# A hybrid mLSTM and attention layer: order of first loads, place of conv and output weights, gates inside the conv, lane order

### What is the reference?

```python
# per batch element: x (2048, 1024), ctx (256, 1024); one layer
sh_a, sc_a, g_a, sh_f, sc_f, g_f = split(silu(c) @ w_ada + b_ada, 6)      # ctx: the same of c_ctx
hx = rmsnorm(x, norm_mix) * (1 + sc_a) + sh_a                             # hc likewise, of ctx
qk, v_m, o_m, gates, q_a, k_a, v_a = split(h @ w_in)                      # h = hc, hx
q_m, k_m = split(silu(dwconv3(qk)))                                       # 4 heads of 128
hm = mlstm forward + mlstm backward (q_m, k_m, v_m, gates), started from the states of ctx
y_m = headnorm(hm) * gain * sigmoid(o_m)
y_a = softmax attention of rope(q_a), rope(k_a), |i-j| <= 128, all of ctx, sink logit   # 8 / 2 heads of 64
x = x + g_a * (concat(y_m, y_a) @ w_out)
a, val = split((rmsnorm(x, norm_ffn) * (1 + sc_f) + sh_f) @ w_up)         # 2816 each
x = x + g_f * ((gelu(dwconv3(a)) * val) @ w_down)
return rmsnorm(x, final_norm)
```

### What was edited?

The first loads are put in another order: `wkvg` and `wqa` right behind the two sixths of `w_ada` on GpSimd's queue, x and the rope table behind more of `w_ada`. The weights of the q and k conv get 8 buffers in place of a ring of 4; the first four (k) lie where q will be written, so the q pieces come behind all k pieces, and the last four are loaded behind the first quarters of the rest of `w_ada`. The gates and the spread of `g_a` become lanes of the first stage. The output weights become eight buffers, four over the value weights `wv` and four over `wo`, each half loaded when its projections are done; four are scaled by `g_a` in the attention stage, four in the mLSTM stage. The projections of v and o may run further ahead of the attention (8 and 6 tiles, before 3 and 3). The scheduler breaks ties in favour of the lane that has stood longest, and requests can carry a rank and a slack of their own; the ConvGLU's down projection gets a slack of 1.5. The second norm's split between ScalarE and VectorE goes from 3 to 5 to 4 to 4. Some durations that the scheduler assumes are changed.

```diff
 # scheduler
-        return max(self.efree[rq.eng], t + 0.06)
+        return max(self.efree[rq.eng], t + 0.06 + rq.slack)
-                c = (t + s[0], s[0])
+                c = (t + s[0] + s[2].rank, s[3])          # s[3]: the step at which the lane last moved
 # first loads
+    kb.dma("pool", wkvg[:], wkvg_d, writes=["wkvg"], kbytes=1114)
+    kb.dma("pool", wqa[:], wqa_d, writes=["wqa"], kbytes=2048)
-    xgate = {0: [W0[4]], 1: [W0[6]], 2: [W0[7]], 3: [W0[0]], 4: [W0[2]]}
+    xgate = {0: [W0[7]], 1: [W0[0]], 2: [W0[2]]}
-        yield Req("sp", [W0[6]])
-        kb.dma("sp", ropet[:], rope_d, reads=[W0[6]], writes=["ropet"], kbytes=1024)
-        yield Req("pool", [W0[7]])
-        kb.dma("pool", wkvg[:], wkvg_d, reads=[W0[7]], writes=["wkvg"], kbytes=1114)
+        yield Req("sp", [W0[1]])
+        kb.dma("sp", ropet[:], rope_d, reads=[W0[1]], writes=["ropet"], kbytes=1024)
+        yield Req("pool")
-        yield Req("pool", [W0[2]])
-        kb.dma("pool", wqa[:], wqa_d, reads=[W0[2]], writes=["wqa"], kbytes=2048)
 # conv weights
-    NWQ = 4
-    wq = [kb.sb("wq%d" % i, [128, KC, 128], BF16, blk(12 + i)) for i in range(NWQ)]
+    NWQ = 8
+    wq = [kb.sb("wq%d" % i, [128, KC, 128], BF16, QK_AT + 2048 * i if i < 4 else blk(8 + i)) for i in range(NWQ)]
-        for j in JORD:
-            yield Req("pool", [W0[3]], rings=[R_wq])
+        for n, j in enumerate(JORD):
+            yield Req("pool", [W0[3]] if n < 4 else [], rings=[R_wq], when=lambda: n < 4 or "rest" in kb.made)
-        yield Req("pe", hs, banks=1, when=lambda: j in wq_of, rings=[R_acc])
+        yield Req("pe", hs, banks=1, when=lambda: j in wq_of and (j >= 4 or len(kmm) == 4 * NG + 4), rings=[R_acc], rank=1.5)
 # gates and spread, before behind kb.run(sig), with the same operations
+    def gates():
+        yield Req("act", GS + ["esink"], when=lambda: all(("kv", ti) in kb.made for ti in range(NTT)))
...
+    sig.append((-0.3, gates()))
+    sig.append((0.0, spread(2, gabc, "gabc", diag, "diag")))
+    kb.run(sig)
 # attention stage
-        yield Req("pe", hk_ + ["wv"], banks=1, when=lambda: ti <= prog["v"] + 3)
+        yield Req("pe", hk_ + ["wv"], banks=1, when=lambda: ti <= prog["fin"] + 8, rank=0.1)
-        yield Req("pe", hk_ + ["wo"], banks=1, rings=[R_rt], when=lambda: t <= prog["fin"] + 3)
+        yield Req("pe", hk_ + ["wo"], banks=1, rings=[R_rt], when=lambda: t <= prog["fin"] + 6)
-    wout = kb.sb("wout", [128, KC, D], BF16, R_AT)
+    wout = [kb.sb("wout%d" % k, [128, D], BF16, (R2 + 2048 * k) if k < 4 else (R0 + 2048 * (k - 4))) for k in range(KC)]
     def load_wout():
-        for k2 in range(4):
-            yield Req("pool", when=lambda: len(pdone) == NTT + NT)
...
+        for k in range(KC):
+            yield Req("pool", when=lambda: len([1 for x in pdone if isinstance(x, tuple) == (k >= 4)]) == (NT if k >= 4 else NTT))
+            kb.dma("pool", wout[k][:], wout_d[:, k, :], writes=["wout%d" % k], kbytes=512)
+    def scale_wout(ks):
+        for k in ks:
+            yield Req("dve", ["wout%d" % k, ("gabc", 0), ("gabc", 1)], slack=2.0)
...
 # mLSTM stage
+    PAT2 = ["act", "dve"] * 4
-    st = [(0.2, load_xb())]
+    st = [(0.2, load_xb()), (-0.5, scale_wout(range(4, KC)))]
 # ConvGLU
-            yield Req("pe", banks=1, when=lambda: all((c, g) in g_done for c in range(c0_, c1_) for g in gs)
+            yield Req("pe", [(gt_of[c], g) for c in range(c0_, c1_) if c in gt_of for g in gs], banks=1, slack=1.5,
```

More of the change, by code:

```diff
@@ L49, with __init__ @@
 class Req:
-    def __init__(self, eng, needs=(), banks=0, rings=(), when=None):
+    def __init__(self, eng, needs=(), banks=0, rings=(), when=None, slack=0.0, rank=0.0):
         self.eng = eng
@@ L57, in __init__ @@
         self.when = when
+        self.slack = slack
+        self.rank = rank
 class KB:
@@ L213, in dma @@
         s = max(self.efree[q], self.dma_free[q])
-        rate = 300.0 if s > 50.0 else 220.0 if q == "pool" else 120.0
+        rate = 300.0 if s > 50.0 else 210.0 if q == "pool" else 110.0
         self.dma_free[q] = s + kbytes / rate
@@ L287, in run @@
             if rq is not None:
-                live.append([rank, g, rq])
+                live.append([rank, g, rq, 0])
+        step = 0
         while live:
@@ L304, in run @@
                 s[2] = rq
+                step += 1
+                s[3] = step
     def build(self):
@@ L545, in pow_op @@
     def pow_op(src, dst, n, skey, dkey):
-        kb.op("pool", lambda e: e.tensor_scalar(dst, src, EPS, None, ALU.add), reads=[skey], writes=[dkey], dur=0.15)
-        kb.op("pool", lambda e: e.tensor_tensor(dst, dst, nhalf[:, 0:n], ALU.pow), reads=[dkey, "nhalf"], writes=[dkey], dur=0.15)
+        kb.op("pool", lambda e: e.tensor_scalar(dst, src, EPS, None, ALU.add), reads=[skey], writes=[dkey], dur=0.23)
+        kb.op("pool", lambda e: e.tensor_tensor(dst, dst, nhalf[:, 0:n], ALU.pow), reads=[dkey, "nhalf"], writes=[dkey], dur=0.47 + 0.15 * n)
     def rstd_op(si):
@@ L701, in kvg_tile @@
         lhs, hk_ = hx_of(ti)
-        yield Req("pe", hk_ + ["wkvg", "gbb", "ropet", "identb"], banks=1)
+        yield Req("pe", hk_ + ["wkvg", "gbb", "ropet", "identb"], banks=1, rank=0.3)
         b = kb.take()
@@ L727, in qa_tile @@
         lhs, hk_ = hx_of(t + NCT)
-        yield Req("pe", hk_ + ["wqa", "ropet", "identb"], banks=1)
+        yield Req("pe", hk_ + ["wqa", "ropet", "identb"], banks=1, rank=0.6)
         b = kb.take()
@@ L774, in build @@
     for i in range(2):
-        sig.append((0.3, lane(range(i, NTT, 2), kvg_tile, i)))
-        sig.append((0.6, lane(range(i, NT, 2), qa_tile, i)))
+        sig.append((0.0, lane(range(i, NTT, 2), kvg_tile, i)))
+        sig.append((0.0, lane(range(i, NT, 2), qa_tile, i)))
     qT = kb.sb("qT", [128, 4, L], BF16, QK_AT)
@@ L782, in build @@
     wo = kb.sb("wo", [128, KC, 512], BF16, R0)
+    gabc = kb.sb("gabc", [128, D], F32, GAB_AT)
+    assert R4 + 3328 + 4096 <= ARENA
+    diag = kb.sb("diag", [128, D], F32, R4 + 3328)
     NAD = 3
@@ L822, in build @@
     left = {j: sum(1 for p in pieces if p[0] == j) for j in JORD}
+    kmm = set()
     def conv_lane():
@@ L844, in conv_piece @@
         mm8(b, lambda k: wb[:, k, :], lambda k: src[:, k, i0:i1], i1 - i0, [w] + hs)
-        left[j] -= 1
-        if left[j] == 0:
-            R_wq.give(w)
+        if j >= 4:
+            kmm.add((j, g))
         yield Req("act", [PS(b), "qkcw"])
@@ L893, in ada_rest @@
             yield from ada_quarter(*QUARTERS[n])
+            if n >= 3:
+                kb.made.add("rest")
     def ada_last():
@@ L904, in build @@
     for i in range(5):
-        sig.append((1.5, conv_lane()))
+        sig.append((0.0, conv_lane()))
     for i in range(NAD):
@@ L908, in build @@
     sig.append((0.3, ada_last()))
-    kb.run(sig)
-    kb.op("dve", lambda e: e.tensor_scalar(gainh[:], gainh[:], 0.5, None, ALU.mult), reads=["gainh"], writes=["gainh"], dur=0.5)
     def spread(q, dst, dkey, diag, gkey):
@@ L934, in build @@
     GS = [("gsb", ti) for ti in range(NTT)]
[L935 to L956, removed]
+    def gates():
+        yield Req("act", GS + ["esink"], when=lambda: all(("kv", ti) in kb.made for ti in range(NTT)))
+        for d_ in range(2):
+            kb.op("act", lambda e, d_=d_: e.activation(lfs[:, :, d_, :], gview[:, :, 1 + 2 * d_, :], AF.Exp, scale=-1.0),
+                  reads=GS, writes=[("lfs", d_)], dur=0.3 + 1.3 * (1 - d_))
+        kb.op("act", lambda e: e.activation(lfs[:], lfs[:], AF.Ln, bias=1.0), reads=[("lfs", 0), ("lfs", 1)], writes=[("lfs", 0), ("lfs", 1)], dur=0.35)
+        kb.op("act", lambda e: e.activation(esink[:], esink[:], AF.Exp), reads=["esink"], writes=["esink"])
+        yield Req("pe", [("lfs", 0)], banks=1)
+        bg = kb.take()
+        def mmg(e):
+            e.matmul(ps1(bg)[:, 0:72], cstf[:, tU, :], lfs[:, :, 0, :], start=True, stop=True)
+            e.matmul(ps1(bg)[:, 72:144], cstf[:, tL, :], lfs[:, :, 1, :], start=True, stop=True)
+            return e.matmul(ps1(bg)[:, 144:288], cstf[:, tO, :], lfs[:], start=True, stop=True)
+        kb.op("pe", mmg, reads=["cstf", ("lfs", 0), ("lfs", 1)], writes=[PS(bg)], dur=0.6)
+        yield Req("act", [PS(bg)])
+        for d_ in range(2):
+            cum = ps1(bg)[:, 72 * d_:72 * (d_ + 1)].rearrange("p (t h) -> p t h", h=4)
+            kb.op("act", lambda e, d_=d_, cum=cum: e.activation(gd[:, 0, :, d_, :], cum, AF.Exp, bias=-LNK),
+                  reads=[PS(bg)], writes=[("gd", 0, d_)], dur=0.25)
+        kb.op("act", lambda e: e.activation(gd[:, 2, :, :, :], ps1(bg)[:, 144:288].rearrange("p (t d h) -> p t d h", d=2, h=4), AF.Exp, scale=-1.0),
+              reads=[PS(bg)], writes=[("gd", 2)], dur=0.3)
+        for d_ in range(2):
+            cum = ps1(bg)[:, 72 * d_:72 * (d_ + 1)].rearrange("p (t h) -> p t h", h=4)
+            kb.op("dve", lambda e, d_=d_, cum=cum: e.tensor_tensor(tmpc[:, :, d_, :], cum, gview[:, :, 2 * d_, :], ALU.add),
```

(42 more changed lines are left out.)

### What does the profiler show before the change?

The page is one execution under the profiler, slowest core; times in us unless marked ns, Lnnn a source line. Parts: engine busy times, 40 slices in busy tenths (PEclk is TensorE's granted clock), DMA queues, the critical chain, the costliest instruction groups (busy, mean ns, idle before and its releaser), DMA issues.

```text
span 1091.9 us, 18779 instructions; the slowest of 8 cores (1076.4 to 1091.9 us)
## 1 busy us (share of the span) xinstructions
PE 868.4 (80%) x5868; PEld 474.8 (43%) x5868; DVE 645.9 (59%) x1267; ACT 456.9 (42%) x755; POOL 326.6 (30%) x391
## 2 busy tenths in 40 slices
PE   0158878767877863767665999999999899999995
PEld 0145544333434432444332555544555445545452
DVE  0036547555776637776764566655656646667786
ACT  2368225565465632555645443420423213304442
POOL 2226440006466723545533062000310012201111
PEclk9989889888899985988887999999999999999998
DMA  9972995520000022111103733220411231202122
GB/s 171 220 193 80 121 124 64 72 45 1 2 2 2 21 53 45 58 60 39 59 5 91 127 59 59 36 42 1 69 30 20 42 53 33 46 4 68 59 91 103
DMA packets 35166, 67.41 MB, mean 62 GB/s; under 512 B 3072, under 2 KB 19456, under 8 KB 34560
## 3 DMA queue, kind: packets, MB, share of 16 engines
q0 software_dynamic: 26432, 37.79, 23.3%
q1 hardware_dynamic: 8640, 28.43, 7.9%
HBM read 95.60 MB, written 8.39 MB: 95 GB/s over the span
## 4 chain that ended last, share of the span: by engine, by line
PE 58%; DVE 14%; DMA 10%; issue 8%; ACT 5%; POOL 3%; DVEq 0%; POOLq 0%; ACTq 0%; SPq 0%
PE pp L680 38%; PE pp L1593 14%; DMA xbuf<-x 3%; DMA adst<-w_ada 3%; DMA wada<-w_ada 2%; DVE acc L855 1%; DVE fac L1542 1%; PE pp L1161 1%; DVE acc L859 1%; PE pp L1132 1%; DVE Cst L1063 1%; DVE yt L1354 1%; DVE fac L1546 1%; ACT pT L1137 1%; DVE Cst L1057 1%
## 5 line engine op out<-in xcount | busy, mean ns | idle before, releaser
L680 PE MATMUL pp<-hxT,wub 128*128 128x410 bf16 (+3 forms) x1760 | 309.7, 338 | 3.1 <-DMA wub<-w_up 3.1
L680 PEld LDWEIGHTS pp<-hxT,wub 128*128 128x128 bf16 x1760 | 172.0, 98 | 139.6 <-issue 5.0
L1593 PE MATMUL pp<-wdb,gT 128*128 128x512 bf16 x704 | 159.1, 387 | 12.8 <-DVE gT L1556 10.2
L1531 ACT ACTIVATE fac<-pp,ffcw 128x410 f32<-128x410 f32 (+1 forms) x110 | 76.1, 692 | 221.1 <-PE pp L680 220.9
L1598 DVE TENSOR_TENSOR x<-pp,x 128x512 f32<-128x512 f32 x128 | 88.6, 692 | 87.2 <-PE pp L1593 87.1
L1593 PEld LDWEIGHTS pp<-wdb,gT 128*128 128x128 bf16 x704 | 69.1, 99 | 101.4 <-issue 24.2
L1542 DVE SCALAR_TENSOR_TENSOR fac<-pp,ffcw,fac 128x410 f32<-128x410 f32 (+2 forms) x110 | 70.7, 642 | 62.6 <-ACT fac L1531 61.7
L1137 ACT ACTIVATE pT<-pp 128x1024 bf16<-128x1024 f32 x78 | 74.9, 1025 | 52.1 <-PE pp L1132 52.1
L1553 ACT ACTIVATE fth<-fac 128x410 f32<-128x410 f32 (+1 forms) x110 | 60.0, 545 | 82.7 <-DVE fac L1546 82.6
L1142 POOL TENSOR_TENSOR pT<-pT,mneg 128x1024 bf16<-128x1024 bf16 x30 | 66.7, 2233 | 43.4 <-ACT pT L1137 43.4
L1546 DVE SCALAR_TENSOR_TENSOR fac<-pp,ffcw,fac 128x410 f32<-128x410 f32 (+1 forms) x110 | 70.9, 644 | 11.8 <-DVE fac L1542 0.5
(11 more groups left out here) (167 smaller groups left out, 1323.1 us busy)
## 6 DMA issues: line engine op xcount, KB each, us to landing
wub<-w_up POOLq DMA_DIRECT2D x22, 512.0 KB, 5.2
xbuf<-x SPq DMA_DIRECT2D x16, 512.0 KB, 13.4
adst<-w_ada POOLq DMA_DIRECT2D x16, 512.0 KB, 10.7
xb<-x SPq DMA_DIRECT2D x16, 512.0 KB, 3.6
out<-x SPq DMA_DIRECT2D x16, 512.0 KB, 2.7
wdb<-w_down POOLq DMA_DIRECT2D x22, 256.0 KB, 5.9
wada<-w_ada POOLq DMA_DIRECT2D x8, 512.0 KB, 22.5
wq<-w_qk POOLq DMA_DIRECT2D x8, 256.0 KB, 8.8
```

The lines of the kernel that those rows point to most:

```text
L680: ins = e.matmul(ps1(b)[:, c0:c0 + n], lhs(k), rhs(k), start=(k == 0), stop=(k == KC - 1))
L1531: kb.op("act", lambda e: e.activation(ac[:, 0:m], ps1(ba)[:, o0 - i0:o1 - i0], AF.Identity, bias=ffcw[:, c, 3:4], scale=ffcw[:, c, 1:2]), ...
L1593: ins = e.matmul(ps1(b), bufof[gk[i]][:, T * 128:(T + 1) * 128], bufof[ws[i]][:, half * 512:(half + 1) * 512], start=(i == 0), stop=(c == ...
```

### How long did it take before?

| | before |
|---|---|
| median of 3 runs | 1102.1 us (1097.56 to 1107.17) |
| the profiled execution, its own time | 1093.4 us |
| its span (slowest core) | 1091.9 us; all cores 1076.4 to 1091.9 |
| TensorE busy | 868.4 us, 80% of the span |
| VectorE busy | 645.9 us, 59% |
| ScalarE busy | 456.9 us, 42% |
| GpSimd busy | 326.6 us, 30% |
| chain that ended last | TensorE 58%, VectorE 14%, DMA 10%, issue 8%, ScalarE 5% |

### What happened to the run time?

The edit saved 4.8% of the run time.

The changed kernel takes 1047.31 us (median of 4 runs, 1043.98 to 1048.59), the kernel before 1099.83 us in the same comparison (1092.66 to 1107.17). The ratio is 0.9524, 95% interval 0.944 to 0.9608: 52 us less, where 31 were forecast. In three later comparisons the kernel before took 1095.0 to 1096.7 us, by which the gain is 48 to 49 us. In some executions the cores of one die show a lower granted clock and the time is several per cent longer; medians and ratios leave those executions out.

The account below looks back on a forecast made before the run. The prediction held that TensorE sets the pace only in the ConvGLU (400 of 409 us), with holes in the stages ahead. Savings of 14 + 3 + 8 + 4 + 2 = 31 us gave 1071 us, between 1046 and 1093.

Parts of the forecast that it names:

- way to a slower kernel: x behind w_ada starts the dense stage 20 us later, ConvGLU holes cost 12 us: 1103 us, stretched attention 1115; slower 0.06.
- The hole at the output weights: 400 to 419 us, before the mLSTM: half the output weights loaded and scaled inside the attention stage saves 14 us.
- Projections into earlier holes by wider limits: 387 to 400 us, TensorE on projections alone: wider limits let some run in earlier holes, saving 3 us.
- The gates inside the conv: 235 to 248 us: gates and gate-vector spread, moved inside the conv, cost VectorE and ScalarE a little; 8 us saved.
- The start: Kernel start, TensorE waiting 43.1 us for w_ada: modulation comes earlier, first rows of x later; 4 us saved.
- The ConvGLU, 2 us: ConvGLU, 601 to 1010 us: at most the 9 us of TensorE idle can be had; 2 us saved.
- The mLSTM, no gain: mLSTM stage: no saving of its own; output-weight scalings come back there as 2 to 4 us of VectorE work.

### Why was the prediction right in direction and some 20 us short?

The main cause of the gain is the order in which the scheduler serves lanes that could start at the same time, together with lower ranks for the lanes of the v and o projections. These two edits alone, in the kernel before, make it faster by a ratio of 0.9761 (0.973 to 0.9791), by half of what the whole change brings (0.9524): 2.9 us in the first stage (less than its cores differ by), 7.3 in the attention, 10.0 in the mLSTM and 6.6 in the ConvGLU, by the medians of the cores. With the old tie rule put back into the changed kernel it took 1078.23 us in place of 1047.31. What the two edits leave to the whole change is 9.2 us in the first stage, 8.3 in the mLSTM and 2.8 in the ConvGLU, less 3.1 that the attention loses. The parts that were put back into the changed kernel come near to that: the gates 6.0 to 8 us, the split of the second norm 5.1 and the durations 3.7, the slack 3.0.

The prediction's direction was right, but the range held partly by luck: the time lies 1.3 us inside its lower end, and the two terms for the output weights and the projections, 17 us in all, were too large by about 15, while the order of lanes, which had no term of its own and stood only in its way to a slower kernel, gave half of the gain.

The order alone does not do it: in the kernel before it gave 0.9989, because the attention stage grew by 16.4 us. The lanes of the v and o projections had ranks of 0.1 and 0.2 on every step, and eleven o projections, 19 us of TensorE, stood at the stage's end. With 0 for both lanes, and 0.1 only on the request that starts a v projection, the stage took 164.5 us in place of 188.2. Which of the two ranks did it was not tried; that the 0.2 made the o projections lose against everything that was ready is the likely reading.

Why an order can be worth so much: an engine works its list in the order written. In the kernel before, the input of the mLSTM's first masked scores (sTm, a VectorE operation on TensorE's products) was finished by 400.7 us; but eight scalings of the output weights stood ahead of it on VectorE, which waited 7.45 us for their load, then scaled for 9.4 us, and came to sTm at 418.2 us (start, duration, engine, line, operation):

```profile
400.31 0.39 PE L1295 MATMUL pp<-qT,kT 128*128 128x128 bf16 x4
...
408.85 9.42 DVE L1204 TENSOR_TENSOR wout<-wout,gabc 128x1024 bf16<-128x1024 bf16 x8 [7.45 <-DMA wout<-w_out]
418.19 2.35 DVE L1300 TENSOR_TENSOR sTm<-pp,cstf 128x1024 bf16<-128x1024 f32 x2
```

The Trainium skill says the same of the queues of ScalarE, VectorE and GpSimd (PSUM — Partial Sum Buffer, section "Engine vs sequencer instructions": they are strict FIFO), and these rows agree with it.

Point by point:

- *The hole at the output weights, 14 us.* The prediction had half of the weights loaded and scaled inside the attention, so that 14 of the 19 us would go. Mis-sized: putting the weights back costs 6.5 us in that stage. The step that failed is "half is loaded and scaled inside the attention stage". The last v projection started at 383.48 us, the loads left from 386.67 us on, the attention's last transposes started at 389.75 us, and four scalings still stood ahead of the mLSTM. TensorE waited 9.8 us where it had waited 19.2. (The prediction also took VectorE's 10.77 us there for the scalings alone; they were 9.42 of it.)
- *Projections into earlier holes by wider limits, 3 us.* Wrong in sign. With the old limits put back the attention stage was 4.4 us shorter (163.2 in place of 167.6 us): with the wide limits the last v projection starts 14 us later in the stage, and the loads wait for it. Nor did the limits move the projections: with order and ranks alone, under the old limits, they left the stage's end too. TensorE worked 113 of 140.9 us in the attention before, but the holes were not open to any added work: the attention grew by about 14 us, with the old limits as with the new, and the end behind it shrank by more. Weights and limits together brought the stage no gain that shows: it took 164.5 us with both as before, once order and ranks were changed, and 167.6 us with the whole change.
- *The gates inside the conv, 8 us.* Right: 6.0 us by putting them back, 8 against two other executions with the same first stage.
- *The start, 4 us, by an earlier modulation.* The first stage lost 12.1 us in all, of which the gates explain 6 to 8; what the order of lanes did there is lost in the spread of its executions. The first loads and the conv's buffers were not tried alone, so what they gave of the rest stays open. On the slowest cores the wait for the first part of `w_ada` fell by 4.2 us, but that for the rest rose by 6.2; what went was a wait of 10.2 us for the attention's values on ScalarE.
- *The ConvGLU, 2 us.* Mis-sized: 9.4 us. The bound, at most 9 us of idle up to 1010 us, was right in kind, and nearly all was to be had: TensorE worked 441.24 of 441.30 us. The order alone gave 6.7 us, the slack 3.0. With the old tie rule, and the slack as changed, the stage took 9.4 us more than before.
- *The mLSTM, no gain.* This is the step that failed outright: the prediction spoke only of 2 to 4 us that the stage would lose to scalings, and it fell from 181.4 to 163.1 us. (Three stages stand ahead of the ConvGLU, not four as the prediction counts, and all three became shorter.) The order gave 8 to 10 us there, the even split of the second norm 5.1, the corrected durations 3.7. The stretch to be read was the one behind the last tile, 41.1 us with TensorE at 24.29: output tiles and norms that had piled up behind the chain. It is 25.1 us now.
- *The way to a slower kernel: x held back starts the dense stage 20 us later, and the new order opens holes of 3% in the ConvGLU.* Neither happened. The loads of x began at 24.1 us in place of 11.5, yet the first projection of a tile of x started at 50.5 us in place of 62.9 (last ones at 152.9 and 140.5), and the order closed the ConvGLU's holes. Its last part, an attention stretched by its projections, did happen: 14.4 us, for which the prediction had put 12 without a row.

### What carries over to other kernels?

When a static schedule is changed, cut both traces at the same instructions and compare stage by stage: a rule that only breaks ties moved three of four stages, by up to 16 us and in both directions, and a total that stays the same (0.9989) can hide 15 us of gain and 16 of loss. Keep the spread of a stage beside its difference: the same first stage took 227.6 to 230.1 us in three executions. Small constant ranks can starve a lane once ties go by age: here it helped to put them on the request that starts a unit of work and not on every step of it. A load placed "inside" a stage is there only if its last condition falls well before the stage's end, so read when the last user of the buffer beneath it runs.

### What did the runs show of the hardware?

Copies on VectorE with a median of 0.43 us took 2.16 us beside GpSimd's multiplication by the mask; the changed kernel's timeline, start and duration:

```profile
375.64 2.57 POOL L1160 TENSOR_TENSOR pT<-pT,mneg 128x1024 bf16<-128x1024 bf16 x1
...
376.33 2.16 DVE L1117 CAST c<-Cst 128x516 bf16<-128x516 f32 x1
```

The copy ends just after the multiplication does. The Trainium skill has it that a GpSimd instruction and a VectorE instruction of certain kinds (in a two-port mode, or with two inputs from SBUF) share a pair of ports, and that the one that starts first has it for its whole instruction while the other waits (SBUF — State Buffer, section "SBUF: two separate sides"); these two rows agree. It does not explain why the attention became longer: on most cores three of these 16 copies took over 2 us before as well as after.

The cores differ mostly in the first stage, where the DMA engines were 72% busy before (25% in the ConvGLU): it took 236.1 to 246.8 us over the cores, and the ConvGLU 489.7 to 490.9 us.
